# Four layer norms: TensorE takes the last tile's share of the sums, and the idle products around them go

## The diff under test

At the four layer norms TensorE no longer waits for VectorE to add the last tile to `dsum` and the last square to `acc`. It takes the sums over tiles 0 to 6 and adds those of X[7] and of the last square in the accumulator, with products of their own; the mean goes to bank 4 instead of bank 7. Seven idle products at each of these norms are gone (at the last norm it had three). VectorE centres tile 0 ahead of the root, and at the ends of the two feed-forward stages it converts one slot of weights in two halves. GpSimd converts all weight pieces of a slot ahead of its rescaling of the tiles, at n3 too.

```diff
-            def norm_finish(site, layer, acc, rs_last):
+            def norm_finish(site, layer, acc, rs_last, *last):
                 m = norm_mem[site]
-                q, d, r = psum[3], psum[7], psum[5]
+                q, d, r = psum[3], psum[4], psum[5]
                 idle = site != "n1"
                 claim(3)
                 if layer:
-                    if idle:
-                        idle_products(3)
                     claim(1)
-                    on.wait_ge(acc, "dsum", site)
+                    on.wait_ge(p_sum, "dsum", site, 6)
                     for i, c in enumerate(blocks):
-                        ins = pe.matmul(psum[1][:, i:i + 1], m["dsum"][:, c], ones[:, 0:1], start=True, stop=True)
+                        pe.matmul(psum[1][:, i:i + 1], m["dsum"][:, c], ones[:, 0:1], start=i == 0, stop=False,
+                                  skip_group_check=True)
+                    claim(4)
+                    pe.matmul(d[:, :], ones, m["dsum"], start=True, stop=False)
+                    on.wait_ge(acc, "acc", site, 6)
+                    for i, c in enumerate(blocks):
+                        pe.matmul(q[:, i:i + 1], m["acc"][:, c], ones[:, 0:1], start=i == 0, stop=False,
+                                  skip_group_check=True)
+                    on.wait_ge(x_res, *last)
+                    for i, c in enumerate(blocks):
+                        ins = pe.matmul(psum[1][:, i:i + 1], X[7][:, c], ones[:, 0:1], start=False, stop=True,
+                                        skip_group_check=True)
                     ins.then_inc(mm.sem, mm.up(site, "means"))
                     freed[1] = [(a_norm, (site, "squared"))]
-                    on.wait_ge(acc, "acc", site, 7)
+                    pe.matmul(d[:, :], ones, X[7], start=False, stop=True).then_inc(mm.sem, mm.up(site, "mean"))
+                    freed[4] = [(d_norm, (site, "centred", 7))]
+                    on.wait_ge(a_norm, site, "sq", 7)
                     for i, c in enumerate(blocks):
-                        ins = pe.matmul(q[:, i:i + 1], m["acc"][:, c], ones[:, 0:1], start=True, stop=True)
+                        ins = pe.matmul(q[:, i:i + 1], m["sq"][0][:, c], ones[:, 0:1], start=False, stop=True,
+                                        skip_group_check=True)
                     ins.then_inc(mm.sem, mm.up(site, "sums"))
-                    claim(7)
-                    pe.matmul(d[:, :], ones, m["dsum"], start=True, stop=True).then_inc(mm.sem, mm.up(site, "mean"))
-                    freed[7] = [(d_norm, (site, "centred", 7))]
...
                 freed[5] = [(d_norm, (site, rs_last, 7))]
-                if idle and site != "n7":
+                if idle and not layer:
                     idle_products(4)
...
+            def convert_half(n, half):
+                s = slice(1024 * half, 1024 * half + 1024)
+                on.wait_ge(w_hi, "slot", n)
+                ins = dve.tensor_tensor(WL[:, n % NW, s], raw[:, n % NRAW, s], WH[:, n % NW, s].bitcast(F), ALU.subtract)
+                if half:
+                    ins.then_inc(w_lo_d.sem, w_lo_d.up("slot", n))
...
-            def sum7(site, *event):
-
-                d = norm_mem[site]["dsum"]
-                on.wait_ge(x_res, *event)
-                on.wait_ge(p_sum, "dsum", site, 6)
-                dve.tensor_tensor(d, d, X[7], ALU.add).then_inc(d_norm.sem, d_norm.up("dsum", site))
...
-            def roots(site, layer):
+            def centre(site, k, *x_done):
+                on.wait_ge(mm, site, "mean")
+                on.wait_ge(*x_done)
+                dve.tensor_tensor(X[k], X[k], psum[4][:, :], ALU.subtract).then_inc(
+                    d_norm.sem, d_norm.up(site, "centred", k))
+
+            def roots(site, layer, *x_done):
                 v = col4[:, 0:4]
                 if layer:
+                    centre(site, 0, *x_done)
                     on.wait_ge(a_norm, site, "squared")
                     on.wait_ge(mm, site, "sums")
                     dve.tensor_tensor(v, psum[3][:, 0:4], col4[:, 4:8], ALU.subtract).then_inc(
...
                 if layer:
-                    for k in range(3):
-                        centre(k)
+                    for k in (1, 2):
+                        centre(site, k, *x_before(k))
                 on.wait_ge(mm, site, "rs")
...
-            sum7("n4", "co", 7)
-            add("n4", 7)
-            roots("n4", True)
+            roots("n4", True, x_res, "co", 0)
             normed("n4", "h4", True, x_before=lambda k: (x_res, "co", k))
...
                             if f == 5 and 2 <= k < 7:
                                 add(site, k - 1)
-                sum7(site, "dn", l, 5, 7)
-                add(site, 7)
+                            if f == 5 and k == 5 and slot[0] < len(SLOTS):
+                                convert_half(slot[0], 0)
                 if slot[0] < len(SLOTS):
-                    convert(slot[0])
-                roots(site, True)
+                    convert_half(slot[0], 1)
+                roots(site, True, x_res, "dn", l, 5, 0)
...
             for k in range(KT):
                 next_piece(k)
+            for k in range(KT):
                 rescale("n4", "h4", k, cC, cD)
```

More of the change, by code:

```diff
@@ L1080, in program_pe @@
                        lambda i, hf=hf: [(x_res, ("co", 4 * hf + i))])
-            norm_finish("n4", True, d_norm, "times")
+            norm_finish("n4", True, d_norm, "times", "co", 7)
             at_end("pe", 4, mm)
@@ L1167, in program_pe @@
             mm.also("end of h4")
-            norm_finish("n5", True, d_norm, "times")
+            norm_finish("n5", True, d_norm, "times", "dn", 0, 5, 7)
             at_end("pe", 5, mm)
@@ L1201, in program_pe @@
                         norm_shift("n6", 3, x_res, "op", 0)
-            norm_finish("n6", True, d_norm, "times")
+            norm_finish("n6", True, d_norm, "times", "op", 7)
             at_end("pe", 7, mm)
             ffn2(1, "n7", "h6")
-            norm_finish("n7", True, d_norm, "times")
+            norm_finish("n7", True, d_norm, "times", "dn", 1, 5, 7)
             at_end("pe", 8, mm)
@@ L1864, in normed @@
                     if layer and k + 3 < KT:
-                        centre(k + 3)
+                        centre(site, k + 3, *x_before(k + 3))
                     if name and k:
@@ L2387, in program_dve @@
                 project(k, bank)
-            sum7("n6", "op", 7)
-            add("n6", 7)
-            roots("n6", True)
+            roots("n6", True, x_res, "op", 0)
             normed("n6", "h6", True, x_before=lambda k: (x_res, "op", k) if k else (d_norm, "n6", "shifted", 0))
@@ L2394, in program_dve @@
             ffn2(1, "n7", 96, "n6", None)
[L2396 to L2403, removed]
+            for k in (1, 2, 5):
+                centre("n7", k, x_res, "dn", 1, 5, k)
             on.wait_ge(a_norm, "n7", "rs")
@@ L2408, in program_dve @@
                 if ahead:
-                    centre(ahead)
+                    centre("n7", ahead, x_res, "dn", 1, 5, ahead)
         def program_pool(pool, on):
```

## The program it belongs to

```python
def layer_norm(x, g, b):
    xf = x.astype(jnp.float32)
    mu = jnp.mean(xf, axis=-1, keepdims=True)
    var = jnp.mean(jnp.square(xf - mu), axis=-1, keepdims=True)
    y = (xf - mu) * lax.rsqrt(var + LN_EPS) * g + b
    return y.astype(x.dtype)

def second_block(x, c, ...):
    for l in range(DEPTH_2):
        ...
        h = modulate_2(x, sh1, sc1)
        y = short_conv_mixer(...)  if l == 0 else forgetting_attention(...)
        x = layer_norm(DEEPNORM_ALPHA * x + g1[:, None, :] * y, ln1_g[l], ln1_b[l])
        h = modulate_2(x, sh2, sc2)
        y = swiglu(h, ffn_w_gate[l], ffn_w_up[l], ffn_w_down[l])
        x = layer_norm(DEEPNORM_ALPHA * x + g2[:, None, :] * y, ln2_g[l], ln2_b[l])
    return x
```

## The kernel as it stood

| | |
|---|---|
| median of 3 runs | 1933.12 us |
| profiled execution, its own time | 1932.42 us |
| its span in the trace | 1930.6 us |
| TensorE busy | 1875.5 us (97%) |
| VectorE busy | 1407.1 us (73%) |
| ScalarE busy | 853.5 us (44%) |
| GpSimd busy | 438.7 us (23%) |
| TensorE's part in the chain that ended last | 67% |
| granted TensorE clock, mean | 0.992 |

### One profiled run, no edit

The page is one execution under the profiler, slowest core; times in us unless marked ns, Lnnn a source line. Parts: engine busy times, 40 slices in busy tenths (PEclk is TensorE's granted clock), DMA queues, the critical chain, the costliest instruction groups (busy, mean ns, idle before and its releaser), DMA issues.

```text
span 1930.6 us, 25635 instructions
## 1 busy us (share of the span) xinstructions
PE 1875.5 (97%) x10248; PEld 1614.1 (84%) x10248; DVE 1407.1 (73%) x2157; ACT 853.5 (44%) x1296; POOL 438.7 (23%) x379
## 2 busy tenths in 40 slices
PE   6999999999999999999999999999999999999997
PEld 4788888878888887888789999977899778999996
DVE  7777665567766766776768787986677776877797
ACT  5677532352222225222534333457677553433343
POOL 4323111021111113001411121135634141112212
PEclk9999999999999999999999999999999999999998
DMA  9622366357667652753232323313221322332331
GB/s 333 163 81 72 127 220 239 109 197 260 242 241 258 242 194 62 297 187 130 67 105 94 107 89 109 110 66 135 67 66 44 98 77 89 108 107 91 109 100 54
DMA packets 142632, 267.76 MB, mean 139 GB/s; under 512 B 4576, under 2 KB 66032, under 8 KB 142513
## 3 DMA queue, kind: packets, MB, share of 16 engines
q1 hardware_dynamic: 137552, 248.59, 38.0%
q0 software_dynamic: 4960, 17.53, 2.6%
HBM read 261.84 MB, written 8.45 MB: 140 GB/s over the span
## 4 chain that ended last, share of the span: by engine, by line
PE 67%; DVE 5%; ACT 3%; POOL 2%; issue 2%; DVEq 0%; POOLq 0%; ACTq 0%
PE ps L739 21%; PE ps L741 21%; PE ps L740 21%; DVE t L1746 1%; DVE t L1798 1%; PE ps L899 1%; ACT t L1366 1%; ACT t L1362 1%; DVE t L1734 1%; PE ps L888 1%; PE ps L877 0%; POOL t L2630 0%; PE ps L916 0%; PE ps L917 0%; PE ps L915 0%
## 5 line engine op out<-in xcount | busy, mean ns | idle before, releaser
L739 PE MATMUL ps<-t 128*128 128x512 f32 (+1 forms) x2936 | 1026.3, 350 | 11.5 <-POOL t L2514 5.1
L741 PE MATMUL ps<-t 128*128 128x512 f32 (+1 forms) x2936 | 1020.1, 347 | 0.0
L740 PE MATMUL ps<-t 128*128 128x512 f32 (+1 forms) x2936 | 1016.6, 346 | 0.0
L739 PEld LDWEIGHTS ps<-t 128*128 128x128 f32 x2936 | 555.7, 189 | 85.0 <-issue 11.0
L741 PEld LDWEIGHTS ps<-t 128*128 128x128 f32 x2936 | 555.2, 189 | 72.1
L740 PEld LDWEIGHTS ps<-t 128*128 128x128 f32 x2936 | 555.5, 189 | 68.6 <-issue 1.0
L1734 DVE TENSOR_TENSOR t<-t 128x2048 fp32r<-128x2048 f32 x97 | 229.5, 2366 | 174.4 <-ACT t L1313 174.4
L1313 ACT ACTIVATE t<-t 128x2048 fp32r<-128x2048 f32 x97 | 185.3, 1910 | 328.6 <-PE ps L741 322.3
L1798 DVE SCALAR_TENSOR_TENSOR t<-ps,t 128x512 f32<-128x512 f32 x184 | 130.0, 746 | 68.1 <-PE ps L741 64.6
L1746 DVE CUSTOM_DVE_ANT_0 t<-t 128x1024 f32<-128x1024 f32 x144 | 168.8, 1220 | 3.6 <-DMA t<-in_ada 3.6
L2419 POOL TENSOR_TENSOR t<-t 128x512 fp32r<-128x512 f32 x88 | 115.4, 1329 | 195.1 <-ACT t L1320 194.4
(11 more groups left out here) (192 smaller groups left out, 1982.5 us busy)
## 6 DMA issues: line engine op xcount, KB each, us to landing
t<-in_ada SPq DMA_DIRECT2D x48, 1024.0 KB, 6.0
t<-in_gate SPq DMA_DIRECT2D x22, 1024.0 KB, 5.3
t<-in_up SPq DMA_DIRECT2D x22, 1024.0 KB, 5.3
t<-in_down SPq DMA_DIRECT2D x22, 1024.0 KB, 5.0
t<-in_w_in SPq DMA_DIRECT2D x17, 1024.0 KB, 6.2
t<-in_w_mlp_in SPq DMA_DIRECT2D x16, 1024.0 KB, 5.4
t<-in_w_mlp_out SPq DMA_DIRECT2D x16, 1024.0 KB, 5.1
t<-in_ada_t POOLq DMA_DIRECT2D x13, 1024.0 KB, 6.3
```

The costliest lines, as they stand in the source:

```text
L739: pe.matmul(o, wh, xh, start=first, stop=False)
L740: pe.matmul(o, wh, xl, start=False, stop=False)
L741: return pe.matmul(o, wl, xh, start=False, stop=last)
```

## On the chip

About level: a run takes 0.44% more time than it did.

The changed kernel takes 1942.73 us, the median of 6 runs (1938.04 to 1944.26); the kernel before took 1933.86 us beside it (6 runs, 1932.42 to 1934.19). The ratio is 1.0044, 95% interval 1.0031 to 1.0057: about 8.5 us slower. The profiled execution took 1942.67 us. The runs of the changed kernel spread over 6 us, those of before over 2 us.

A forecast was written before the change was run, and what follows sets the result against it. TensorE, busy 97% of the span, was taken as the bound. About 3.5 us of later tiles against 2.3 and 0.7 us gained came near zero; 5.5 us of lower clock tipped it to 1938.5 us, range 1931.5 to 1943.5.

The forecast's parts named there:

- 3.5 for the longer row: Four norms with a mean: first normalised tile 0.4 to 1.1 us late at inner three, about 1.3 at last; 3.5 in all.
- 5.5 for the clock: Without idle products, clock low into next products: about 2 us lost at fourth and fifth norms each, 1 to 2 more at sixth.
- the clock would tip a sum near zero: Other terms sum to near zero; falls of TensorE's granted clock at inner norms decide; slower by over 0.2% given 0.57.
- one hidden centring: At the norms, one centring now hides in the wait for the sums of squares, giving back about 0.6 us.
- 2.3 us of TensorE's waits for converted weights: TensorE waited 2.3 us in three places for GpSimd's conversion of weights; GpSimd's new order should remove this.
- The 0.7 us for idle products that ran too long at the sixth norm: Sixth norm: idle products ran past need; their removal gains about 0.7 us.

## Looking back

### Why the prediction was right, and where its sum was off

**The direction and the range were right, the size was short.** 1938.5 us was forecast, 5.4 us over the median before; measured were 1942.73 us, 8.9 us over the median beside it (8.5 us by the ratio), near the upper end of the range. The terms of the forecast (3.5 for the longer row, 5.5 for the clock, less 2.3 and 0.7) make 6.0 us; it counted all but the clock as near zero.

**The main cause is TensorE's granted clock at the norms.** With the seven idle products at each norm (three at the last) alone taken out of the old kernel, it went from 1932.38 to 1937.70 us (ratio 1.0027, about 5.2 us of the 8.5). The mean granted clock of its runs was 0.984 to 0.988, as low as in the changed kernel (0.984 to 0.989); with the idle products it had been 0.990 to 0.994. Its profile shows 0.50, that is 1.2 GHz, at the fourth, fifth and sixth norms, of which the first two had run at 1.00 in the profile before. The prediction's step that the clock would tip a sum near zero was right. The Trainium skill, "TensorE: Matmul & The Clock Gate", section "What's actually happening", says that the slow clock is the default and that activity releases it, and it lists two levels. This case agrees on the levels: each stretch stands at 1.00 or 0.50, and only the microseconds in which the clock changes show values between. What activity does is less plain here: at the fourth norm of the changed kernel the clock fell at 931.5 us, while the windows showed TensorE 1.00 busy.

**The clock's price came out in total, but not norm by norm.** About 2 us each were forecast for the fourth and fifth norms and 1 to 2 us for the sixth, 5.5 us together; taking the idle products away alone cost 5.2 us. But in the profile of the changed kernel the clock fell at the fourth norm in the middle of the sums, at 931.5 us, and stayed low until 945.2 us: the second broadcast product took 2.05 us instead of 1.10, the last sums 1.71 instead of 0.95, the spread 2.08 instead of 1.16, and then came 5 us of products at half speed. The norm took 25.66 us, against 20.52 us with the same row of sums at full clock, in the changed kernel with four idle products put back behind the spread: 5.1 us, not 2. At the last norm the forecast had no price for the clock; there it fell in the sums, and that stage was 3.1 us longer instead of 1.3. In that other kernel, where the last norm is the same and the clock held until behind the spread, the last norm took 18.26 us instead of 20.46, so 2.2 of the 3.1 us are the clock.

**Where the clock falls was right only on the average.** At the sixth norm 1 to 2 us more were forecast, but in the profiled run the clock held there and the norm took 20.38 us against 20.76 before. In another kernel it fell: with the idle products alone removed, the sixth norm took 22.53 us with the clock low for 10.2 us. The runs show the same lottery: the changed kernel took 1938.04 us in the run with the mean clock of 0.989 and 1944.26 us in the one with 0.984. That the total of the clock's terms came so close is in part luck.

**The longer row of sums was sized right at full clock.** 0.4 to 1.1 us were forecast for each inner norm, from four groups of sums and two broadcast products in a row, less one hidden centring. With the clock at 1.00 in both, the old sums (the old kernel with GpSimd's new order alone) reached the next stage's first product at the sixth norm in 8.39 us and the new ones in 9.38 us; at the fourth norm it was 8.66 us in the old kernel and 9.55 us in the changed one with four idle products put back. Over four norms that makes about 4 us, an estimate, against 3.5 us forecast. By the runs the row is worth more: the whole change without its row of sums took 1934.63 us (ratio 1.0013), so the row makes about 6 us of the 8.5 by difference, with an uncertainty of about 3 us. Whether the 2 us between 4 and 6 are clock or noise stays open.

**GpSimd's order removed its waits; the gain is not clear of the noise.** 2.3 us of TensorE's waits for converted weights were to go. With that order alone in the old kernel they went, and the median fell from 1932.38 to 1930.09 us, but the ratio, 0.9991 (0.9982 to 1.0001), gives 1.7 us and includes 1.

**The 0.7 us for idle products that ran too long at the sixth norm was a misreading.** There the four products behind the spread took 3.06 us in the old kernel because the clock was low; with the clock held they took 1.89 us, and TensorE still stood idle for 0.73 us. What they lost there was the low clock's doing, and with the clock held there was nothing to gain from their removal. The first line is from the kernel before, the second from the one with GpSimd's order alone:

```profile
1564.78 3.06 PE L821 MATMUL ps<-t 128*128 128x256 f32 x8
...
1561.66 1.89 PE L821 MATMUL ps<-t 128*128 128x256 f32 x8
```

**The sum as measured:** idle products gone +5.2, row of sums +6, GpSimd's order -1.7 by its ratio, and about -1 us for the two half conversions of weights, for which the forecast had no term and which were not run alone: +8.5 us. The row and the half conversions are differences, so the sum closes by construction. With the row at the 4 us that the timelines show it makes 6.5 us, and the other 2 us have no cause shown.

### What to carry to other kernels

Idle products in a tail of short work are no waste if the granted clock falls without them: read the clock in windows of a microsecond before and behind them, and price their removal by what the next stage does at half speed. Taking an addition off another engine by giving its operands to TensorE one by one did not pay here, where TensorE is the engine that ends last: two additions of 0.7 us were traded for three more pieces of 0.9 us on the path. And when a change has several parts, run each alone, since one that may pay (GpSimd's order) was hidden in a loss.

### What the runs showed of the hardware that was not expected

The clock fell while TensorE's records were busy without a gap: from 928 to 931 us the changed kernel's windows show 1.00 busy and the granted clock 1.00, and at 931.5 us it went to 0.50. What ran there were sums with one column each and one broadcast product. Idle products make such falls rarer (the old kernel's mean granted clock was 0.990 to 0.994 with them, 0.984 to 0.988 without) but do not rule them out. With the old sums and all idle products the clock held at the fourth norm in the profile of before, but fell there at 930.1 us in the profile with GpSimd's new order alone. With the new sums and all idle products it fell at 933.5 us. How often it falls differs from run to run of one kernel: the change without its row of sums took between 1931.41 us (mean clock 0.990) and 1939.81 us (0.984).
